# Expert stages: GpSimd waits for and drains its indirect transfers once per expert

## The edit

In the loop over experts on GpSimd, the wait for the scatters of the expert before now stands ahead of the gathers of the next one. A wait for the gathers up to the present expert and a drain of GpSimd follow it. All three are left out for the first expert. The waits at the end of the stage stay.

```diff
 
                 gather(0)
                 for e in range(EXPERTS):
-
-
+                    if e:
+
+                        pool.wait_ge(s_sc, e * 80)
+                        pool.wait_ge(s_xe, (e + 1) * 32)
+                        pool.drain()
                     pool.wait_ge(s_tx, e + 1)
                     gather(e + 1)
 
-                    if e:
-                        pool.wait_ge(s_sc, e * 80)
                     pool.wait_ge(s_yr, e * 3 + 1)
                     for j in range(4):
```

## The program it belongs to

```python
def _expert_choice_ffn(h, w_router, w_gate, w_up, w_down):
    b, length, _ = h.shape
    cap = EC_FACTOR * length // N_EXPERTS
    aff = jax.nn.softmax((h @ w_router).astype(jnp.float32), axis=-1)
    gate, idx = lax.top_k(jnp.swapaxes(aff, 1, 2), cap)
    bi = jnp.arange(b)[:, None, None]
    xe = h[bi, idx]
    hid = jax.nn.silu(jnp.einsum('becd,edf->becf', xe, w_gate)) * jnp.einsum('becd,edf->becf', xe, w_up)
    ye = jnp.einsum('becf,efd->becd', hid, w_down)
    return jnp.zeros_like(h).at[bi, idx].add((gate[..., None] * ye).astype(h.dtype))
```

## The kernel as it stood

| what | value |
|---|---|
| median of 3 runs | 3892.91 us (3890.5 to 3894.04) |
| the profiled execution, own time | 3889.33 us |
| its span in the profile | 3887.5 us |
| TensorE matmul busy | 3469.9 us (89%) |
| VectorE busy | 1830.7 us (47%) |
| ScalarE busy | 1279.8 us (33%) |
| GpSimd busy | 368.5 us (9%) |
| DMA, mean rate | 203 GB/s |
| mean granted TensorE clock | 0.934 of full speed |

### Its profile

One profiled execution on the slowest core, in us unless ns is written; L12 is line 12 of the kernel. 1 busy time (PEld: TensorE's weight loads), 2 busy tenths in 40 slices (PEclk: granted clock), 3 DMA queues, 4 the chain that ended last, 5 costly groups with the idle time before them and its releaser, 6 DMA issues. The chain is left out here.

```text
span 3887.5 us, 58255 instructions
## 1 busy us (share of the span) xinstructions
PE 3469.9 (89%) x23815; PEld 2919.4 (75%) x23815; DVE 1830.7 (47%) x3029; ACT 1279.8 (33%) x2042; POOL 368.5 (9%) x355
## 2 busy tenths in 40 slices
PE   4999898979499999996899999589996499999995
PEld 2999643448499999995799999455555499999994
DVE  6233366555533333333444555688885533333333
ACT  4223312024133332223433223356664133322222
POOL 0000000000011111111010000000000011111111
PEclk6999899989699999997899999799996699999997
DMA  6556302055588888884143443676664488888884
GB/s 226 178 197 211 136 7 73 0 180 173 196 290 283 284 291 292 292 292 134 55 138 105 148 154 110 224 261 228 228 228 161 162 284 284 292 291 293 291 292 164
DMA packets 412726, 789.76 MB, mean 203 GB/s; under 512 B 22071, under 2 KB 107772, under 8 KB 412299
## 3 DMA queue, kind: packets, MB, share of 16 engines
q1 hardware_dynamic: 384012, 701.15, 51.3%
q0 software_dynamic: 28368, 86.61, 7.4%
q10 hardware_dynamic: 208, 0.10, 0.0%
HBM read 678.89 MB, written 108.90 MB: 203 GB/s over the span
## 5 line engine op out<-in xcount | busy, mean ns | idle before, releaser
L2016 PEld LDWEIGHTS moe_banks<-moe_xt,mix_ring 128*128 128x128 f32 x8192 | 1011.3, 191 | 5.5 <-issue 3.2
L2016 PE MATMUL moe_banks<-moe_xt,mix_ring 128*128 128x144 f32 x8192 | 1012.6, 287 | 3.1 <-ACT moe_xt L2051 3.1
L62 PE MATMUL ssdin_banks<-h_leading,ssdin_w_split 128*128 128x384 f32 x1920 | 412.0, 344 | 0.0
L2038 PE MATMUL moe_banks<-moe_down_parts,moe_hid_parts 128*128 128x512 f32 x1536 | 357.5, 392 | 0.0
L2096 DVE TENSOR_TENSOR moe_hid<-moe_banks,moe_sg 128x128 f32<-128x128 f32 x256 | 74.7, 292 | 580.6 <-ACT moe_sg L2074 580.6
L62 PEld LDWEIGHTS ssdin_banks<-h_leading,ssdin_w_split 128*128 128x128 f32 x1920 | 337.1, 188 | 14.4 <-issue 13.6
L2038 PEld LDWEIGHTS moe_banks<-moe_down_parts,moe_hid_parts 128*128 128x128 f32 x1536 | 285.8, 188 | 71.4 <-issue 13.2
L2086 DVE TENSOR_TENSOR moe_down_parts<-mix_ring,moe_down_parts 128x2048 fp32r<-128x2048 f32 x128 | 292.3, 2283 | 0.0
L1983 POOL DMA_INDIRECT x_dram<-moe_yc,mix_idx_quarter x128 | 167.6, 1310 | 1087.9 <-DVE moe_yc L2107 1058.6
L2974 PE MATMUL scan_banks<-scan_w,scan_yc 128*128 128x512 f32 x576 | 257.5, 601 | 0.0
L62 PE MATMUL hyin_banks<-h_leading,hyin_w_split 128*128 128x384 f32 x1152 | 238.3, 338 | 11.5 <-DVE hyin_w_split L751 11.5
(11 more groups left out here) (412 smaller groups left out, 4370.3 us busy)
## 6 DMA issues: line engine op xcount, KB each, us to landing
mix_ring<-in_moe_w_gate SPq DMA_DIRECT2D x64, 2048.0 KB, 7.9
mix_ring<-in_moe_w_up SPq DMA_DIRECT2D x64, 2048.0 KB, 12.8
mix_ring<-in_moe_w_down SPq DMA_DIRECT2D x64, 2048.0 KB, 17.8
early_ring<-in_ada_w SPq DMA_DIRECT2D x96, 512.0 KB, 6.7
scan_cum<-row_dram SPq DMA_DIRECT2D x36, 1024.0 KB, 6.2
ssd_w<-in_ssd_in_w SPq DMA_DIRECT2D x40, 512.0 KB, 4.2
scan_states<-s_dram SPq DMA_DIRECT2D x36, 512.0 KB, 7.7
s_dram<-ssdin_work SPq DMA_DIRECT2D x64, 256.0 KB, 2.0
```

Source lines behind the costliest of these rows:

```text
L62: ins = pe.matmul(out(piece), w_at(w[a], k), h_k(h[b], k, piece), start=(k == 0 and a == 0 and b == 0), stop=(k == KD - 1 and a == 1))
L2016: ins = pe.matmul(pb[:, 2 * (f % 2) + j, 0:SLOTS], ring[:, 2 * half + j, k, col:col + P], xt[:, k, :], start=(k == 0), stop=(k == KD - 1))
L2038: ins = pe.matmul(pb[:, LAT_BANK[half], :], hid_parts[:, a, k, :], wd[:, half, b, k, :], start=(k == 0 and a + b == 0), stop=(k == KD - 1 ...
```

## Forecast, written ahead of the run

The prediction took TensorE to bound the expert stages. Later gathers would fit with some 8 us unused and the stage ends would not move, so the sum on the path was zero: 3893 us, range 3886 to 3900.

## Measured

The kernel needs nearly the same time, 0.44% less.

| | before | after |
|---|---|---|
| median, us | 3892.8 (3890.5 to 3894.62, 6 runs) | 3876.03 (3872.09 to 3876.99, 6 runs) |
| span of the profiled execution, us | 3887.5 | 3873.4 |
| TensorE matmul busy, us | 3469.9 | 3469.3 |
| GpSimd busy, us | 368.5 | 368.3 |

The ratio after to before is 0.9956, 95% interval 0.9944 to 0.9968: the kernel became 16.8 us faster. TensorE and GpSimd do the same work as before. So it is idle time that has become shorter.

The account below looks back on a forecast made before the run.

Parts of the forecast that it names:

- TensorE bounds the expert loops: Expert stages: TensorE busy for all of a 47.54 us stretch, one expert of layer 1, at full granted clock.
- the gathers may start up to 9 us later without harm: Expert loops: 30 pairs of gathers start at most 9 us later; rows land about 3342, needed at 3349.85.
- the added drain costs nothing in the loop: Expert loops: with wait and drain, some 8 us before the transposes stay unused; sum on the path zero.
- a term of 2.3 us: Worst ordinary sum for the gathered rows: 3330.75, plus some 2.3 for two issues and the drain, plus 9.1.
- The end of the stage keeps its own wait: Stage end: 15.2 us between the end of the last scatter's issue and the next stage's first load; neither end moves.
- The change removes nothing: GpSimd's expert loop: one wait moves ahead of the gathers; a wait already met and a drain are added.
- The way to slower: Expert loops: wait and drain 15.2 us, gathers 18; rows 7 us late, 30 times, about 4100 us; slower had chance 0.05.

## Afterwards

### Why the prediction was wrong

The forecast was no change, 3893 us with a range of 3886 to 3900 and a chance of 0.92 for within 0.2% of the time before. The kernel took 3876.03 us against 3892.8, ratio 0.9956 (0.9944 to 0.9968).

The main cause is the added drain of GpSimd: it shortens the end of each stage, where everything stood still at a price that grows with the number of indirect transfers GpSimd has issued since its last drain, about 0.08 us for each. Before, a stage had 114 of them and the DMA engines were silent for 11.2 us (layer 0) and 11.3 us (layer 1) between the last scatter's traffic and the next stage's first load. After, 7 are left and the silence is 2.5 and 2.65 us. The stretch from the last scatter to that load fell from 16.55 to 8.39 us and from 16.75 to 8.16 us, 16.75 us in all. With the drain alone, the waits where they had been, the kernel took 3876.49 us; with the moved waits and no drain it took 3893.07 us. So the drain is the cause, and the waits count for nothing. That the time goes by the number of transfers is shown by a single drain half way, which left a silence of 6.4 us (3883.33 us), and by the same kernel with 24 small gathers more behind that drain, which left 8.5 us (3888.81 us).

Point by point:

- The prediction held that TensorE bounds the expert loops and that the gathers may start up to 9 us later without harm. That was right, though some moved a little further: they stand 8.7 to 9.9 us behind the scatter's issue instead of 0.3, and an expert takes 47.52 us as before.
- That the added drain costs nothing in the loop was right, but its size was not. It stood in a term of 2.3 us, of which two issues alone take 2.2 (1.00, 0.30 and 0.88 us), so it was put at 0.1. It took 1.2 us for 7 transfers, and 9.3 us for 107 in the kernel with one drain only, all of it in idle time of GpSimd.
- The step that failed is the one on the stage's end: "The end of the stage keeps its own wait", 15.2 us from the end of the last scatter's issue to the next load, "and neither end moves". The 15.2 us were taken as something that the change does not touch, and nothing was said of what fills them. The DMA engines were silent for the last 11.3 of them, and with the drain this silence fell to 2.65 us. The trace of before held the hint: in the loop, a scatter and the gathers behind it had all landed by 3330.75, 9.5 us after the end of the scatter's issue and in the midst of weight traffic, so an undisturbed scatter could not account for 15.2.
- The sentence "The change removes nothing" failed for the same reason: it overlooked that a drain in idle time can take time away from the end of the stage, which lies on the path.
- The way to slower that the prediction named, gathered rows that come late for their transposes, did not come. Even where a single drain at the last expert put the gathers 17.06 us behind the scatter's issue, TensorE did not wait for them.

The Trainium skill, page "VectorE: DVE Perf Modes", section "The DRAIN you can't avoid", speaks of boilerplate drains from the preamble and postamble, on all five engines, that take a constant 12 ns or so. The drains here are others, put into the loop of GpSimd with transfers behind them, and they took 1.2 to 9.3 us: that figure can't be carried over to them. The page "DMA: Bandwidth & Descriptors" of the Trainium skill, section "SWDGE vs HWDGE vs iDMA", says that GpSimd computes the descriptors of its transfers by a program and puts them on rings. That would go with a price paid by GpSimd for each transfer, and with a stop when a number of them has gathered; no row here shows the rings, or what GpSimd does in a drain.

### What to carry to other kernels

Where a stage ends and all engines stand still, look at the DMA engines in narrow slices: silence between the last transfer and the next stage's first load is no transfer, and an engine may be at work there unseen. If GpSimd has issued many indirect transfers in the stage, try one drain in its idle time shortly before the last of them; one served as well as fifteen here. The idle time has to be long enough for it: 9.3 us for 107 transfers, on top of the wait for the scatter. A new instruction on an engine that is off the critical path may still shorten the barrier that the engine meets later.

### What the runs showed of the hardware

- A drain of GpSimd takes about 0.65 us and 0.08 us for each indirect transfer since its last one (1.2 us for 7, 9.3 us for 107), though the waits ahead of it had seen all of them land. The number counts: 24 gathers of 16 rows more behind the drain added 2.1 us to the silence at the stage's end, where a price by rows, fitted to the kernel before, gives 0.6.
- Without a drain GpSimd stopped by itself at the 129th indirect transfer of a stage, for 5.74 and 6.00 us, and the end of the stage then cost 5.2 us, about as much as 37 to 40 transfers do. With a drain in between, a stage of 165 transfers had no such stop. Why the stop took less than a drain of 107, 9.3 us, stays open, and so does whether it clears all 128.
- Only indirect transfers were counted; whether plain transfers issued by GpSimd cost as much at a stage's end wasn't tried.
